# The end of an attention stage on one core: branch products regrouped by column half, and the output product opened with its first four k-tiles

## The edit

The branch units are reordered: all three branches for column half 0, then all three for column half 1. The first four k-tiles of the sum are transposed between the two halves of unit 16, the other four between the two halves of the first output unit. The output product runs k-tiles 0 to 3 for both column halves and then k-tiles 4 to 7 for both. The two `keep_busy` calls around the transposes are gone, and so are the waits for all banks to be free. ScalarE's `hi` calls and VectorE's `lo` calls are placed anew around the two steps that write `AH` and `AL`.

```diff
--- before.py
+++ after.py
@@ -98,13 +98,8 @@
     return tuple(("g", b, c, k0) for c in range(2) for k0 in (0, 4))
 
 
-def branch_units(b):
-
-    return tuple(("b", b, c, 0) for c in range(2))
-
-
 ATT_UNITS = (gate_units(0) + gate_units(1) + gate_units(2)
-             + branch_units(0) + branch_units(1) + branch_units(2))
+             + tuple(("b", b, c, 0) for c in range(2) for b in range(3)))
 N_PAIRS = N_HEADS // 2
 ATT_UNITS_IN = ((0, 1),) + tuple((u,) for u in range(2, 12))
 ATT_INSIDE = 12
@@ -116,6 +111,8 @@
     return 6 if u < ATT_INSIDE else (0, 2, 6)[(u - ATT_INSIDE) % 3]
 
 
+
+MERGED_BANKS = (4, 6)
 
 FEATURE_TPS = (2, 4, 6, 8, 10, 12, 20, 22)
 
@@ -630,7 +627,9 @@
                     m_unit(w, w_in2, k0, 4, A_COL + D * b + 512 * c)
                 else:
                     m_unit(w, w_br[b], 0, 4, 512 * c)
-            m_matrix(w, w_out2, 0, 2)
+            for k0 in (0, 4):
+                for c in range(2):
+                    m_unit(w, w_out2, k0, 4, 512 * c)
             with sp.Fori(0, 2) as e:
                 half(w.after_groups(e), ("w_gate_2", "w_up_2", "w_down_2"), e)
 
@@ -771,6 +770,15 @@
                         kk = 4 * q + k
                         act.activation(AH[:, kk, :], ps[:, bank + k // 2, SEQ * (k % 2):SEQ * (k % 2) + SEQ], ACT.Identity,
                                        scale=scale if isinstance(scale, float) else scale[:, kk:kk + 1]).then_inc(f_high, 1)
+
+            def merged_high(q):
+
+                act.wait_ge(tp_done, FEATURE_TPS[6] - 1 + q)
+                for k in range(4):
+                    act.activation(AH[:, 4 * q + k, :],
+                                   ps[:, MERGED_BANKS[q] + k // 2, SEQ * (k % 2):SEQ * (k % 2) + SEQ], ACT.Identity,
+                                   scale=0.5).then_inc(f_high, 1)
+                halves_set[0] += q
 
             def squares(src):
 
@@ -1449,9 +1457,11 @@
                 his(w, len(units) - 1)
                 if ATT_UNITS[units[-1]][3] == 4:
                     gate(units[-1])
-            his(w, len(ATT_UNITS) - ATT_INSIDE)
-            features_high(0.5)
+            his(w, 4)
+            merged_high(0)
             his(w, 3)
+            merged_high(1)
+            his(w, 2)
             first_squares(3)
             hi(w)
             second_squares(3)
@@ -2365,22 +2375,32 @@
                     head_values(slot - 1)
                 stream_half(units[-1], 1)
             head_values(N_PAIRS - 1)
-            for u in range(ATT_INSIDE, len(ATT_UNITS)):
-                for i in range(TT):
-                    stream_half(u, i)
-            pe.wait_ge(ps_free, w.pair)
-            keep_busy(w, 3)
-            pe.wait_ge(ts_ready, 2 * 8)
-            for q in range(2):
-                bank = pair(w)
+
+            def merged_transposes(q):
+
+                pe.wait_ge(ts_ready, 2 * 7 + 1 + q)
                 for k in range(4):
                     for i in range(TT):
-                        ins = pe.transpose(ps[:, bank + k // 2, SEQ * (k % 2) + 128 * i:SEQ * (k % 2) + 128 * (i + 1)],
+                        c0 = SEQ * (k % 2) + 128 * i
+                        ins = pe.transpose(ps[:, MERGED_BANKS[q] + k // 2, c0:c0 + 128],
                                            TS[:, i, 512 * q + 128 * k:512 * q + 128 * (k + 1)], ident)
                 ins.then_inc(tp_done, 1)
-            keep_busy(w, 3)
+
+            for u in range(ATT_INSIDE, len(ATT_UNITS)):
+                stream_half(u, 0)
+                if u == ATT_INSIDE + 4:
+                    merged_transposes(0)
+                stream_half(u, 1)
             new_input()
-            m_matrix(w, 2, by_tile=True)
+            out_banks = []
+            for c in range(2):
+                p, bank = w.next_pair()
+                out_banks.append(bank)
+                pe.wait_ge(ps_free, p - 2)
+                m_unit(w, bank, 0, 4, KT, between=(lambda: merged_transposes(1)) if c == 0 else (lambda: None))
+            for c in range(2):
+                m_unit(w, out_banks[c], 4, 4, KT, by_tile=c == 1)
+            w.next_pair(), w.next_pair()
             stage[0] = 8
             transposes(w, 10)
             new_input()
@@ -3782,16 +3802,40 @@
                 for u in units:
                     finish(u)
             finish_pair(N_PAIRS - 1)
+
+            def merged_low(q):
+
+                for k in range(4):
+                    kk = 4 * q + k
+                    dve.wait_ge(f_high, counts["high"] + 2 * (k // 2) + 2)
+                    ins = dve.scalar_tensor_tensor(
+                        AL[:, kk, :], ps[:, MERGED_BANKS[q] + k // 2, SEQ * (k % 2):SEQ * (k % 2) + SEQ],
+                        0.5, AH[:, kk, :].bitcast(fp), ALU.mult, ALU.subtract)
+                counts["high"] += 4
+                counts["tp"] += 1
+                ins.then_inc(a_ready, 1)
+                counts["a"] += 1
+                dve.wait_ge(a_ready, counts["a"])
+
+            out_unit = first_unit + len(ATT_UNITS)
             for u in range(ATT_INSIDE, len(ATT_UNITS)):
                 lo(w)
+                if u == ATT_INSIDE + 5:
+                    merged_low(0)
                 finish(u)
+                if u in (ATT_INSIDE + 2, ATT_INSIDE + 5):
+                    dve.sem_inc(ts_ready, 1)
             counts["ts"] += 2
-            dve.sem_inc(ts_ready, 2)
-            features_low(w, 0.5)
-            first_unit = w.unit - LEAD
+            counts["half"] += 1
+            lo(w)
+            merged_low(1)
+            los(w, 2)
             for c in range(2):
-                los(w, 2)
-                residual(w, c, first_unit + 2 * c + 2, tile=5 if c else None, s=x_part)
+                if c:
+                    lo(w)
+                residual(w, c, out_unit + 3 + c, tile=5 if c else None, s=x_part)
+            w.next_pair(), w.next_pair()
+            dve.sem_inc(ps_free, 2)
             normalise(X, True)
             first_parts(w, vec[:, V_GFFN:V_GFFN + 8])
             low_parts(w, vec[:, V_GFFN:V_GFFN + 8])
```

## The computation

```python
merged = (jax.nn.sigmoid(a_m) * (merge_heads_2(y_m) @ w_br_moba[layer])
          + jax.nn.sigmoid(a_f) * (merge_heads_2(y_f) @ w_br_fox[layer])
          + jax.nn.sigmoid(a_c) * (merge_heads_2(y_c) @ w_br_mem[layer]))
x = x + merged @ w_out[layer]
h2 = rms_norm(x, g_ffn[layer])
x = x + (jax.nn.silu(h2 @ w_gate[layer]) * (h2 @ w_up[layer])) @ w_down[layer]
```

## Where the time went without the edit

| | |
|---|---|
| Time, median of 3 runs | 1423.59 us (1422.53 to 1425.56) |
| Profiled execution, its span | 1425.7 us |
| PE busy over the span | 1388.3 us (97%) |
| DVE, ACT busy over the span | 1132.9 us (79%), 786.0 us (55%) |
| Stretch 1203.60 to 1209.50 us | PE busy 4.61 of 5.90 us, granted clock 1.00 |
| Stretch 1209.50 to 1231.60 us (output product) | PE busy 22.05, DVE 12.41, ACT 10.90 of 22.10 us |
| 128x512 matmuls from 1068.29 us, one each 0.42 us | 0.63 us each, at half clock for about 3.4 us |
| 128x512 matmuls from 1071.44 us, one each 0.23 us | 0.40 us each, at full clock |

### Its profile

The page is one execution under the profiler, slowest core; times in us unless marked ns, Lnnn a source line. Parts: engine busy times, 40 slices in busy tenths (PEclk is TensorE's granted clock), DMA queues, the critical chain, the costliest instruction groups (busy, mean ns, idle before and its releaser), DMA issues.

```text
span 1425.7 us, 20730 instructions
## 1 busy us (share of the span) xinstructions
PE 1388.3 (97%) x8128; PEld 1177.9 (83%) x8128; DVE 1132.9 (79%) x1285; ACT 786.0 (55%) x856; POOL 6.6 (0%) x9
## 2 busy tenths in 40 slices
PE   5998999999999999999999999999999999999999
PEld 4987898998997878788888888887877787888887
DVE  3799997878897778989899898997876677666564
ACT  1656443335464656777777678665674433444442
POOL 0000000000000000000000000000000000000000
PEclk9999999999999999999999999999999999999999
DMA  9976699986644557999999999956353335456653
GB/s 355 349 285 218 226 360 320 330 292 238 192 150 148 179 185 259 353 340 320 342 337 324 338 349 348 328 198 200 128 204 119 118 120 176 131 165 208 195 165 110
DMA packets 200464, 345.84 MB, mean 243 GB/s; under 512 B 10592, under 2 KB 89024, under 8 KB 196288
## 3 DMA queue, kind: packets, MB, share of 16 engines
q1 hardware_dynamic: 193392, 338.71, 69.5%
q10 hardware_dynamic: 6992, 6.02, 1.4%
HBM read 343.66 MB, written 1.05 MB: 242 GB/s over the span
## 4 chain that ended last, share of the span: by engine, by line
PE 80%; DVE 11%; issue 4%; ACT 3%; DMA 1%; SPq 1%; DVEq 0%; ACTq 0%
PE ps L1478 20%; PE ps L1480 20%; PE ps L1479 20%; PE ps L1546 5%; DVE wlo L2425 4%; PE ps L1548 3%; ACT whi L694 2%; PE ps L2037 1%; PE ps L1583 1%; DMA Z<-in_ada_w 1%; PE ps L2281 1%; PE ps L1524 1%; PE ps L1533 1%; PE ps L1526 1%; DVE Z L2885 1%
## 5 line engine op out<-in xcount | busy, mean ns | idle before, releaser
L2425 DVE TENSOR_TENSOR wlo<-raw,whi 128x2048 fp32r<-128x2048 f32 (+2 forms) x195 | 425.2, 2190 | 79.9 <-ACT whi L694 73.1
L694 ACT ACTIVATE whi<-raw 128x2048 fp32r<-128x2048 f32 (+2 forms) x195 | 357.8, 1836 | 228.5 <-PE ps L1480 191.7
L1478 PE MATMUL ps<-whi,AHL 128*128 128x512 f32 (+1 forms) x816 | 322.2, 395 | 6.3 <-DVE wlo L2425 3.3
L1479 PE MATMUL ps<-wlo,AHL 128*128 128x512 f32 (+1 forms) x816 | 313.0, 384 | 0.0
L1480 PE MATMUL ps<-whi,AHL 128*128 128x512 f32 (+1 forms) x816 | 313.0, 384 | 0.0
L1478 PEld LDWEIGHTS ps<-whi,AHL 128*128 128x128 f32 x816 | 154.3, 189 | 45.4 <-DVE wlo L2425 11.2
L1480 PEld LDWEIGHTS ps<-whi,AHL 128*128 128x128 f32 x816 | 154.2, 189 | 28.4
L1479 PEld LDWEIGHTS ps<-wlo,AHL 128*128 128x128 f32 x816 | 154.3, 189 | 25.0
L1478 PE MATMUL ps<-whi,HH 128*128 128x512 f32 x432 | 171.5, 397 | 1.1 <-DVE HL L3477 0.6
L1480 PE MATMUL ps<-whi,HL 128*128 128x512 f32 x432 | 168.4, 390 | 0.0
L1479 PE MATMUL ps<-wlo,HH 128*128 128x512 f32 x432 | 168.3, 390 | 0.0
(11 more groups left out here) (416 smaller groups left out, 1913.3 us busy)
## 6 DMA issues: line engine op xcount, KB each, us to landing
raw<-in_w_in SPq DMA_DIRECT2D x26, 1024.0 KB, 5.1
raw<-in_ada_w SPq DMA_DIRECT2D x25, 1024.0 KB, 6.2
raw<-in_moe_w_up SPq DMA_DIRECT2D x24, 1024.0 KB, 7.1
raw<-in_h_w_in SPq DMA_DIRECT2D x16, 1024.0 KB, 5.6
raw<-in_moe_w_gate SPq DMA_DIRECT2D x16, 1024.0 KB, 6.7
raw<-in_moe_w_down SPq DMA_DIRECT2D x16, 1024.0 KB, 6.4
acc<-in_moe_w_down SPq DMA_DIRECT2D x16, 1024.0 KB, 7.3
Z<-in_ada_w SPq DMA_DIRECT2D x14, 1024.0 KB, 6.8
```

What stands on the lines that cost most here:

```text
L694: act.activation(whi[:, h, 0:n], w.at[s][:, 0:n], ACT.Copy).then_inc(w_hi, 1)
L1478: pe.matmul(o, sh, mh, start=first, stop=False)
L1479: pe.matmul(o, sh, ml, start=False, stop=False)
L2425: dve.tensor_tensor(wlo[:, h, 0:n], w.at[s][:, 0:n], whi[:, h, 0:n].bitcast(fp), ALU.subtract)\
```

## Expected

TensorE was taken to bound the kernel, one unit in 5.44 us, except for the gap. A 0.7 us gain at the product's end, lost again at the stage's end, summed to +1.5 us, 1425.1; with possible half clock, 1425.5 us, range 1423.0 to 1428.2.

## Measured

Change in run time: +0.20%.

The changed kernel takes 1427.45 us (median; 1424.28 to 1427.72), the kernel before 1424.14 us (1422.53 to 1426.31) in the same comparison, 16 runs of each. The ratio is 1.0020, 95% interval 1.0013 to 1.0026: slower by some 2.8 us (1.9 to 3.7; the two medians alone lie 3.3 us apart).

A forecast was written before the change was run, and what follows sets the result against it.

The forecast's parts named there:

- The idle in place of the old gap: Before the output product: TensorE, through unit 17 at 1204.2, idles about 3.7 us until VectorE finishes at 1207.9.
- the old gap: Last branch matmul to first output matmul: 6.2 us, transposes needing 1.9; taken alone the change could give back 4.3 us.
- The late end: End of the output stage: last residual ends at about 1233.8 against 1232.3, 1.5 us later, moving everything behind it.
- The clock: After the 3.7 us idle: clock may fall to half for some 3.4 us, costing 1.6 us more; chance two in five.
- The sum of the likeliest case: Whole kernel: product ends 0.7 us sooner, but the last residual 1.5 us later, so +1.5 us, 1425.1.
- The sentence on the other side: VectorE or ScalarE reach the sum's first parts earlier, the 3.7 us idle vanishes, the late residual shrinks: 1421.4 us.

## Review

### Why the prediction was right, and where its sum was short

**The idle in place of the old gap: right.** It was forecast that ScalarE writes the sum's first high parts ahead of the first output unit's, so VectorE starts late on a row of work (low part, merge, low part, low parts of the sum) and TensorE idles 3.7 us. The trace has 3.40 us, VectorE waiting 5.42 us for that high part and then working without a break up to 0.1 us ahead of the first output matmul. With the first output unit's high part moved ahead of the sum's on ScalarE, and nothing else changed, the idle was 0.91 us and the kernel took 1422.6 us, faster than before the change (1423.95 us beside it; ratio 0.9988, where the change as made has 1.0020). This is the main cause of the outcome: about 4 us, 2.5 us of idle that vanished and 1.6 us of half clock behind it. The Trainium skill, "TensorE: Matmul & The Clock Gate", section "Architectural detail: the array is 16× 32×32, not 1× 128×128", says that ScalarE's and VectorE's queues are strictly first in, first out; the trace agrees, as ScalarE sat idle 7.06 us behind the high parts of the sum with a weight unit's high part next in its program.

**The late end: right.** Column half 0 is complete one unit later, its residual and squares come later, and the last unit's low part stands ahead of the last residual. Forecast was an end of the last residual 1.5 us later with a product done 0.7 us sooner, so 2.2 us more behind the product; measured 1.85 us more (2.74 us instead of 0.89). With the output product by column half again, and nothing else undone, it was 0.89 us, and the kernel took 1424.8 us (ratio 1.0006).

**The clock: the step that was short.** The sum of the likeliest case, +1.5 us, left the clock full, and a fall to half clock after the idle was given two chances in five, at 1.6 us. It fell in all three traces with that idle. The trace of the kernel before already spoke for more than two in five: it has 2.89 us of idle up to 532.66 us, and the clock of 532 to 538 us is 0.50. The cost was right: seven unread matmuls in the idle time kept the clock at 1.00, shortened the product from 24.34 to 22.75 us, and the kernel took 1424.9 us against 1426.4 us without them. The Trainium skill, same page, section "What's actually happening", describes a gate that lets the clock be full only while the engine is active; the granted clock here, 0.72 over the 6 us that begin in the idle and 1.00 with unread matmuls in it, agrees. With the clock counted the forecast sum is +3.1 us; measured were +2.3 us up to the next transposes, from trace to trace, and +2.8 us by the ratio of 1.0020.

**What the change was worth by itself.** The transposes between products do save time: with the two orders put right, high part first and product by column half, the kernel took 1421.2 us, ratio 0.9976 to the kernel before. The forecast called 4.3 us the most that the gap could give; 3.3 us of it show between the last head products and the last residual in that kernel's trace (2.7 us in the times), and 0.9 us of idle stayed, in which VectorE finishes the low parts of the sum. Ahead of them in its program stands a low part of 2.29 us for a unit that TensorE takes only one unit later; putting it behind them was not tried. From the anchor to the last residual the account closes: 3.3 us gained, 4.1 lost by the order on ScalarE with its half clock, and 1.8 by the late end make +2.6 us, and +2.55 were measured.

**Range and chances.** 1425.5 us was forecast, in 1423.0 to 1428.2; 1427.45 us was measured, in the range and nearer its upper end. Of the 1.95 us between them 0.55 are the kernel before itself, 1424.14 us in this comparison and 1423.59 when the forecast was made. "Within 0.2%" was given 0.58 and "slower by over 0.2%" 0.35; the ratio of 1.0020 lies on the border of the two, and its interval on both sides. The sentence on the other side said that the late residual shrinks once the idle vanishes, and gave 1421.4 us. That the number is close to the time with both orders put right is luck: with the idle cut to 0.91 us alone the late residual stayed at 2.74 us and the kernel took 1422.6 us, and it took the product by column half as well to reach 1421.2.

### What to carry to other kernels

When a piece of work is moved ahead on the engine that bounds the kernel, walk through the programs of the engines that feed it: each waits in order, and one instruction whose input comes late holds back all that is behind it, here the high part of a weight unit, which could have started 4.6 us earlier (at 1189.0 us, when its buffer was free, and not at 1193.6). Regrouping a product so that all outputs finish late pays only where the inputs really are late; look first whether the old order would have waited (here it did not: 24.35 us for the product against 24.34). Remove unread matmuls only where no idle is left, and count how many instructions one of them becomes.

### What the runs showed of the hardware

- The clock fell behind 3.4 us of idle between two long busy stretches and stayed at half for 3.4 us, in three of three traces. It fell as TensorE started again or up to some 0.4 us later (in the first trace of the changed kernel TensorE starts at 1204.05, and the clock is 0.50 from there to 1207.4; in the second it starts at 1204.29, and the clock is 1.00 up to 1204.7 and 0.51 from there to 1208.1). The cost was 1.6 us each time. Behind the 1.38 us of idle that the kernel before has there the clock stayed at 1.00.
- Shorter idle times were followed by half clock too, in some executions and not in others. Two places ahead of the change show it, where the eight traces (of seven kernels that differ only behind them) have the same work. At about 530 us TensorE idled 2.39 to 2.89 us, and the clock fell in seven of the eight traces (in one it stayed at 1.00, behind 2.62 us). At about 1065 us it idled 1.37 us in all eight, and the clock fell in one of them, that of the kernel before. So a short idle is not safe, and one trace doesn't tell what it costs.
- An unread matmul of fp32 operands (128x256) was two instructions in the trace, 0.22 us each: 14 calls gave 28 rows and 6.20 us. The matmuls on fp32r operands (128x512) were one instruction each, one in 0.23 us, and so were the transposes of the fp32 sum (8 calls, 8 rows).
- At half clock the 512-column matmuls started one each 0.43 us, at full clock one each 0.23 us. The Trainium skill, "TensorE: Matmul & The Clock Gate", section "Wait — 56ns, not 53.3ns?", has 426.7 ns and 215.7 ns from start to start. The first agrees; at full clock this kernel's matmuls are 0.227 us apart, 0.01 us more than that, and the measurement decides.
- The two traces, of before and after, differ in half-clock stretches far from the change (525 to 560 us, 1060 to 1100 us), and were 3.75 us apart at the anchor, up to which they run the same work. Two stretches at half clock more, at 1.6 us each, are 3.2 us of that. A difference of 0.2% is read from an anchor just ahead of the change.
